# Handing z and the triangular-solve coefficients to the second scan of a GLA / Gated-DeltaNet trunk: store order, buffer places and z staging

## The chip, the cores and the metric

The kernel runs on one core of a Trainium2 chip. The metric is the device time of one execution in microseconds, the median of several runs. The profile is of one execution; its times count from its first instruction. Engines: PE (TensorE), DVE (VectorE), ACT (ScalarE), POOL (GpSimd), SP (SyncE, which here only issues DMAs). ACT issues some DMAs too, on a queue of its own.

## The reference

Two layers over 16 meta tokens and 1024 tokens, width 1024, in float32: first gated linear attention (GLA), then Gated DeltaNet (GDN). The change lies in the second one only:

```python
qkv = jax.nn.silu(causal_depthwise_conv(qkv, conv_w))          # 8 heads, q/k 128 wide, v 256 wide
q, k = l2_norm(q) * GDN_DK ** -0.5, l2_norm(k)
beta = sigmoid(beta_logit);  g = cumsum(log_a)                 # per chunk of 64 tokens (meta: 16)
m = where(strict, (kb @ k.T) * decay_mat, 0)                   # kb = k * beta
u, w = split(triangular_solve(I + m, [v * beta, kb * exp(g)]))
a_qk = (q @ k.T) * decay_mat
def step(s, (q_c, k_c, u_c, w_c, a_c, tot)):                   # one chunk after the other
    v_new = u_c - w_c @ s
    o = q_c @ s + a_c @ v_new
    s = s * tot + k_c.T @ v_new
out = h + (rms_norm(o, head_norm) * silu(z)) @ w_out           # z = rms_norm(h) @ w_z
```

## The kernel before, in words

GDN has two parts, each written once per engine: `gdn_in` (F) and `gdn_scan` (B). The engines run their own instruction streams and meet through semaphores.

**gdn_in** projects q, k, v tile by tile, then z: 32 tiles of 128 tokens x 512 columns, in four column groups of eight token tiles; `F.tiles` is 24, the number of z tiles ahead of the last group. Every z tile ends in a PSUM bank, ACT applies silu and copies it to a staging place in SBUF (`z_out`, L2423; counted by `ni_zev`), and a DMA stores it to DRAM (`store_z`, L2043). There are four staging places. Tiles 0 to 23 use all four in turn, tiles 24 to 31 alternate between places 1 and 2 (`z_slot`, L1871). Before a place is written again, `z_stored` waits for its last store. For tiles 16 to 25 ACT itself issues the stores, between its other work. Under the z products DVE inverts the 64x64 triangular matrices of all 128 (head, chunk) pairs, one pair to a partition, in the tile `sc`. It ends with `weigh` (L2617): a multiplication by beta, in place. The matrix and the masked scores of a pair lie together, 64 x 128 floats or 32 KB on its partition; the tensor of them all is `gdn_ua`, 4 MB in DRAM. The small one for the meta tokens is `gdn_uam`. Partition 16h+c holds head h, chunk c.

**gdn_scan** then goes through the 16 chunks in order. SP's queue loads what each needs: `ua` (coefficients), `kt` (keys), `kq` (keys and queries), `ek` (their decays), `v`, `og` (z), and the rows of the output weight `w_out` (`load_rows`). On PE, `meta` comes first: two small products with 10 or 6 z products between them (`fill`), so that PE has work while other engines answer. The z products of tiles 26 to 31 are this filling through chunks 0 to 3; after that the output projection is. `meta` begins only when `ni_zev` shows 26 z tiles evacuated, since its products use banks of tiles 24 and 25 (L2973).

In a chunk PE does k@s and q@s (L3011, L3016), waits for `ua`, multiplies (L3025), waits for the copies `vn` of ACT and DVE and for `ns_kdec`, the keys weighed by POOL (`weighed`, L3263), then updates the state (L3044) and reads out (L2999). The state `St` is held in SBUF. POOL's `decayed` (L3258) multiplies `kq` by `ek`.

**Order on SP's queue at the hand-over (L2033 to L2039, L2897 to L2910).** SP waits for `ni_u` at 4, stores `gdn_uam` and the whole of `gdn_ua`, loads the meta inputs, `kt` of chunks 0 and 1, waits until all of `gdn_ua` is in DRAM, loads `ua` of chunk 0, then `ek` of chunk 1, two rows of `w_out`, z of chunks 0 and 1, three more rows, and enters the loop over chunks.

**Places.** The scan's buffers stand one behind the other from word 4192 of the arena (`behind`). `sc`, from which `gdn_ua` is stored, covers words 4192 to 12384. What lies in there may be written only when the store is complete. Before, these are `St`, `oT_hi`, `oT_lo` and `og`; `vn`, `kt`, `ua` and `h` lie behind.

Of the kernel before, what the change touches and what calls it, by code (L numbers as in the profile page):

```python
# [111 lines left out]
def bc(ap, shape):  # L112
    return ap.broadcast_to(shape)
# [1687 lines left out]
def gdn_in(S, E, T, A, H, bank, w_in):  # L1801
# [8 lines left out]
    if True:  # L1810
# [60 lines left out]
        def z_slot(k):  # L1871

            return k % 4 if k < G3 * TT else 1 + k % 2

        def z_stored(eng, k):

            if k < G3 * TT:
                eng.wait_ge(S(f"ni_z_out{k % 4}"), 16 * (k // 4 + 1))
            else:
                eng.wait_ge(S(f"ni_zl_out{k % 2}"), 16 * ((k - G3 * TT) // 2 + 1))  # L1880

# [20 lines left out]
        def sync(sp, ahead):  # L1902
# [132 lines left out]
            sp.wait_ge(S("ni_dec_in"), 16 + 16 * NH)  # L2035
            sp.wait_ge(S("ni_u"), 4)
            sp.dma_start(T.gdn_uam, m_rows).then_inc(S("ni_uam_out"), 16)
            sp.dma_start(T.gdn_ua, sc[:, 0:2 * C * C].rearrange("p (j x) -> p j x", x=2 * C)).then_inc(S("ni_ua_out"), 16)

        def store_z(sp, k):  # L2040
            sp.wait_ge(S("ni_zev"), k + 1)
            grp, t = k // TT, k % TT
            sp.dma_start(T.gdn_z[t * P:(t + 1) * P, :].rearrange("t (p x) -> t p x", p=2)[:, :, grp * NDV:(grp + 1) * NDV],  # L2043
                         zs[z_slot(k)].rearrange("t (p x) -> t p x", p=2))\
              .then_inc(S(f"ni_z_out{k % 4}" if k < G3 * TT else f"ni_zl_out{k % 2}"), 16)

# [366 lines left out]
        def z_out(act, k):  # L2413
            act.wait_ge(S("ni_zdone"), k + 1)
            if k < 4:
                act.wait_ge(S("ni_vtr"), 3 * (NV // P))
            elif k < G3 * TT:
                z_stored(act, k - 4)
            elif k < G3 * TT + 2:
                z_stored(act, G3 * TT - 4 + z_slot(k))  # L2420
            else:
                z_stored(act, k - 2)
            act.activation(zs[z_slot(k)], z_bank(k), ACT.Silu).then_inc(S("ni_zev"), 1)  # L2423

        def gpsimd(pool):
# [12 lines left out]
            def meta_systems():  # L2438
# [25 lines left out]
        def vector(dve):  # L2464
# [154 lines left out]
            def weigh():  # L2619

                beta = gs[:, 1, :].rearrange("p (j o) -> p j o", o=1)
                dve.wait_ge(S("ni_inv"), steps(C))
                for r, c in ((slice(0, 32), slice(0, C)), (slice(32, C), slice(32, C))):
                    dve.tensor_tensor(sc_rows[:, r, 0, c], sc_rows[:, r, 0, c],
                                      bc(beta[:, r, :], [P, 32, c.stop - c.start]), ALU.mult).then_inc(S("ni_u"), 1)
                dve.wait_ge(S("ni_minv"), steps(NMETA))
                dve.tensor_tensor(m_rows, m_rows, bc(m_g[:, 1, :].rearrange("p (j o) -> p j o", o=1),
                                                     [NH, NMETA, NMETA]), ALU.mult).then_inc(S("ni_u"), 2)

            def steps(size):  # L2630

                n, s = 0, 2
                while 2 * s <= size:
                    n += 2 * (2 * s - 1) if s <= 8 else size // (2 * s) * (1 + 4 * (s // (4 if s == 32 else s // 2)))
                    s *= 2
                return n

# [69 lines left out]
def gdn_scan(S, T, A, bank, F, w_out, head_norm, out_norm, out):  # L2707
# [5 lines left out]
    if True:  # L2713
# [10 lines left out]
        behind.end = ahead.end  # L2724
        St = behind.take([P, NH, NDV])
        oT_hi = behind.take([P, KO, P], F32R)
        oT_lo = behind.take([P, KO, P], F32R)
        kq_at, ek_at, St_at = 0, 2 * NH * 2 * C, ahead.end
        last_hi = A.at(St_at, [P, KO, P], F32R)
        last_lo = [A.at(n, [P, KO // 2, P], F32R) for n in (kq_at, ek_at)]  # L2730
        og = [behind.take([P, HP, NDV]) for n in range(2)]
        vn = behind.take([P, HP, NDV])
        kt = [behind.take([P, HP, NDK]) for n in range(2)]
        ua = [behind.take([P, HP, 2, C]) for n in range(2)]
        h = [behind.take([P, D]) for n in range(2)]
        junk = T.hn_hi_f32[:, :, D:TP]
# [66 lines left out]
        def sync(sp):  # L2803
# [45 lines left out]

            def load_meta():  # L2850
                for p in range(2):
                    sp.dma_start(um[RM[p], :, :], T.gdn_uam.rearrange("(h p) j i -> p j h i", p=2)[p])\
                      .then_inc(S("ns_in_m"), 16)
                tokens(sp, vm, T.gdn_v, 0, NMETA, RM, S("ns_in_m"))
                keys(ktm, 0, NMETA, RM, S("ns_in_m"))

# [8 lines left out]
            def chunk(m):  # L2865
# [19 lines left out]
                if m == 2:  # L2885
                    for k in range(F.tiles + TT - 2, F.tiles + TT):
                        F.z_stored(sp, k)
                    load_rows(14, 15)
# [18 lines left out]
            for k in range(F.tiles - 4, F.tiles + 1):  # L2907
                F.z_stored(sp, k)
# [158 lines left out]
        def scalar(act):  # L3067
# [53 lines left out]
            def chunk(m):  # L3121
# [36 lines left out]
        def vector(dve):  # L3158
# [38 lines left out]
            def chunk(m):  # L3197
# [56 lines left out]
        def gpsimd(pool):  # L3254
# [190 lines left out]
```

## Time and profile before

| | us |
|---|---|
| Median of 3 runs | 1464.18 |
| Lowest and highest run | 1459.64, 1467.25 |
| Profiled execution: span from first to last instruction | 1462.2 |
| PE busy in it | 1425.5 (97%) |
| DVE, ACT, POOL busy | 762.5, 461.6, 419.0 |

The profiled execution has no clocked time of its own beside its span; the median of the runs is 2.0 us above the span. PE is busy nearly all the time, so the time is PE's work, its gaps, and the stretches in which its clock is granted at half. The rows further down show one such place, where z hands over to the second scan, from about 1070 to 1120 us.

### The profile page before, as it was taken

What the parts mean: (1) busy time and instruction counts of PE and PEld (TensorE: products, weight loads), DVE (VectorE), ACT (ScalarE), POOL (GpSimd) and SP (SyncE); (2) the same over time, 40 slices, a digit from 0 to 9 for tenths busy, and PEclk for the clock granted to TensorE, in tenths of its full rate; (3) what the DMA queues carried; (4) which work ended last, traced back from release to release, by engine and by line L of the source; (5) the groups of instructions that cost most, each with busy time, mean ns of one, the idle gap of its engine ahead of it and who ended that gap; (6) DMA issues with size and microseconds to landing.
All of it is one profiled execution on the core that took longest, in us unless ns stands there. A gap on an engine that the chain in (4) does not pass through costs nothing.

```text
span 1462.2 us, 21408 instructions
## 1 busy us (share of the span) xinstructions
PE 1425.5 (97%) x8458; PEld 1198.3 (82%) x8458; DVE 762.5 (52%) x937; ACT 461.6 (32%) x957; POOL 419.0 (29%) x358
## 2 busy tenths in 40 slices
PE   7999999999999999999999999999989999999997
PEld 5777799978888888999999999978867767777776
DVE  5223622234444356645645698789944654444442
ACT  4332731133222243333344533421232631111121
POOL 3212043442101121212211167243442441222210
PEclk9999999999999999999999999999999999999999
DMA  5521244476444224444454222336368895555530
GB/s 193 175 87 36 80 131 147 146 254 209 158 159 163 75 58 116 128 107 111 112 155 160 84 80 74 92 92 178 115 210 231 247 233 146 148 148 159 166 87 29
DMA packets 213918, 200.35 MB, mean 137 GB/s; under 512 B 62873, under 2 KB 177065, under 8 KB 213570
## 3 DMA queue, kind: packets, MB, share of 16 engines
q1 hardware_dynamic: 207234, 187.53, 43.0%
q10 hardware_dynamic: 6592, 11.54, 2.9%
q8 instruction: 64, 1.05, 0.3%
q14 instruction: 28, 0.23, 0.1%
HBM read 131.93 MB, written 67.09 MB: 136 GB/s over the span
## 4 chain that ended last, share of the span: by engine, by line
PE 53%; DVE 6%; ACT 2%; DMA 2%; issue 1%; SPq 1%; DVEq 0%; POOLq 0%; ACTq 0%; POOL 0%
PE banks L2157 17%; PE banks L2955 12%; PE banks L2224 12%; DVE gdn L2476 4%; PE banks L2051 2%; PE banks L3044 2%; PE banks L3011 2%; PE banks L3016 2%; PE banks L2075 1%; PE banks L3025 1%; DMA gdn<-gdn_v 1%; PE banks L2999 1%; DMA gdn_z<-gdn 1%; PE banks L2968 1%; ACT gdn L2302 1%
## 5 line engine op out<-in xcount | busy, mean ns | idle before, releaser
L2157 PE MATMUL banks<-hn_hi,gdn 128*128 128x352 f32 x1488 | 300.5, 327 | 0.0
L2157 PEld LDWEIGHTS banks<-hn_hi,gdn 128*128 128x128 f32 x1488 | 242.1, 188 | 4.8 <-issue 3.1
L2476 DVE SCALAR_TENSOR_TENSOR gdn<-gdn,conv_taps,gdn 128x1040 f32<-128x1040 f32 x96 | 175.9, 1832 | 13.6 <-ACT gdn L2288 10.8
L882 PE MATMUL banks<-gdn,hn_hi 128*128 128x512 f32 x528 | 168.1, 400 | 4.0 <-POOL gdn L604 3.1
L2224 PE MATMUL banks<-gdn,hn_hi 128*128 128x512 f32 x512 | 163.8, 400 | 1.8 <-ACT gdn L2423 1.4
L2428 POOL TENSOR_TENSOR gdn<-gdn,gdn 128x1024 fp32r<-128x1024 f32 x31 | 87.1, 2810 | 270.3 <-ACT gdn L2263 270.3
L2157 PE MATMUL banks<-hn_lo,gdn 128*128 128x352 f32 x744 | 158.2, 321 | 0.0
L2157 PEld LDWEIGHTS banks<-hn_lo,gdn 128*128 128x128 f32 x744 | 125.6, 188 | 0.0
L882 PEld LDWEIGHTS banks<-gdn,hn_hi 128*128 128x128 f32 x528 | 99.2, 190 | 28.8 <-ACT gdn L434 3.9
L2224 PEld LDWEIGHTS banks<-gdn,hn_hi 128*128 128x128 f32 x512 | 96.2, 190 | 29.1 <-issue 3.1
L882 PE MATMUL banks<-gdn,hn_lo 128*128 128x512 f32 x264 | 104.5, 396 | 0.0
L2224 PE MATMUL banks<-gdn,hn_lo 128*128 128x512 f32 x256 | 102.7, 401 | 0.0
L2955 PE MATMUL banks<-gdn,gdn 128*128 128x512 f32 x384 | 95.5, 397 | 1.4 <-DVE gdn L3170 1.2
L2433 POOL TENSOR_TENSOR gdn<-gdn,gdn 128x512 fp32r<-128x512 f32 x32 | 63.3, 1983 | 101.9 <-ACT gdn L2274 101.9
L1269 PE MATMUL banks<-gdn,gdn 128*128 128x512 f32 x384 | 91.7, 397 | 0.0
L2955 PEld LDWEIGHTS banks<-gdn,gdn 128*128 128x128 f32 x384 | 70.3, 188 | 24.4 <-issue 8.6
L1269 PEld LDWEIGHTS banks<-gdn,gdn 128*128 128x128 f32 x384 | 71.5, 188 | 16.6
L2955 PE MATMUL banks<-hn_hi,gdn 128*128 128x512 f32 x256 | 74.6, 398 | 0.0
L2302 ACT ACTIVATE gdn<-gdn 128x1040 f32<-128x1040 f32 x32 | 34.3, 1073 | 123.7 <-DVE gdn L2476 123.7
L3267 POOL TENSOR_SCALAR gdn<-gdn 128x4 f32<-128x4 f32 (+1 forms) x23 | 4.4, 192 | 238.4 <-ACT hn_hi_f L3143 198.5
L942 PE MATMUL banks<-hn_hi,gdn 128*128 128x344 f32 (+1 forms) x384 | 72.6, 322 | 0.0
L3220 DVE SCALAR_TENSOR_TENSOR gdn<-gdn,gdn_decb,banks 128x256 f32<-128x256 f32 x120 | 48.3, 476 | 30.3 <-PE banks L3044 30.3
(315 smaller groups left out, 2286.4 us busy)
## 6 DMA issues: line engine op xcount, KB each, us to landing
gdn<-in_gdn_w_in SPq DMA_DIRECT2D x32, 512.0 KB, 4.1
gdn<-in_x SPq DMA_DIRECT2D x16, 512.0 KB, 4.1
gdn<-in_gla_w_in SPq DMA_DIRECT2D x32, 256.0 KB, 4.7
gdn_kq<-gdn SPq DMA_DIRECT2D x16, 512.0 KB, 3.8
gdn_v<-gdn SPq DMA_DIRECT2D x16, 512.0 KB, 3.5
gdn<-in_gdn_w_in SPq DMA_DIRECT2D x32, 256.0 KB, 4.8
gdn<-gdn_kq SPq DMA_DIRECT2D x16, 512.0 KB, 3.7
gdn<-gdn_ek SPq DMA_DIRECT2D x16, 512.0 KB, 5.8
```

What stands on the lines that cost most here:

```text
L882: mm = pe.matmul(out_bank(g, u, i), h_[:, kt, k], piece_of(w_, q), start=(kt == 0 and e == 0), stop=(kt == KT - 1 and e == 2))
L942: mm = pe.matmul(bank[n % 2 * 3 + b][:, 0:m], w_[:, kt, :], h_[:, kt, PAD + s:PAD + s + m], start=(kt == 0 and e == 0), stop=(kt == KT - 1 ...
L1269: mm = pe.matmul(pY[:, n, :], o[:, kt, :], w[:, kt, n * 512:(n + 1) * 512], start=(k == 0), stop=(k == 3 * KT - 1))
L2051: mm = pe.transpose(bank[:, c, :], src[:, s:s + P], T.eye)
L2157: last = pe.matmul(a[:, b, 0:m], w[n % 2][:, kt, :], x[:, kt, PAD + s:PAD + s + m], start=(kt == 0 and e == 0), stop=(kt == KT - 1 and e = ...
L2224: mm = pe.matmul(z_bank(grp * TT + t), x[:, kt, P + t * P:P + (t + 1) * P], z_half(w, p_), start=(kt == 0 and e == 0), stop=(kt == KT - 1 ...
L2302: act.activation(dst, cv[:, :], ACT.Silu).then_inc(S("ni_silu"), 1)
L2428: pool.tensor_tensor(lo[n % 2][:, :, :], st_of(n)[:, :, :], hi[n % 2][:, :, :].bitcast(F32), ALU.subtract).then_inc(S("ni_wlo"), 1)
L2433: pool.tensor_tensor(z_half(lo, p_), z_half(st, p_), z_half(hi, p_).bitcast(F32), ALU.subtract).then_inc(S("ni_zlo"), 1)
L2476: dve.scalar_tensor_tensor(cv[:, :], xs[:, tap:tap + L], T.cw[:, tap, t:t + 1], cv[:, :], ALU.mult, ALU.add).then_inc(S("ni_conv"), 1)
L2955: mm = pe.matmul(pY[half].rearrange("p (a b) -> p a b", b=P), o, w_[:, 4 * half:4 * half + 4, :], start=(i == 0), stop=(i == n - 1))
L3220: dve.scalar_tensor_tensor(St[:, hd, :], St[:, hd, :], T.decb[:, hd, m:m + 1], pS[rnd][p][:, a, :], ALU.mult, ALU.add).then_inc(S("ns_su"), 1)
```

## The change

Four edits, all at the hand-over:

1. **Store.** `gdn_ua` is no longer stored by one DMA of 128 partitions. After beta is multiplied in, two DMAs store chunks 0 and 1 (`FIRST = 2`), each of 8 partitions 16 apart. The remaining 14 chunks of each head are stored by `store_ua`, eight DMAs of 14 neighbouring partitions, after `ua` of chunk 0 has been loaded. The meta coefficients are weighed by POOL at the end of its inversion (`ni_um`) and no longer by DVE, and are stored as soon as SP gets there.
2. **Buffers.** `oT_hi`, `oT_lo`, `og`, `h[0]` and `kt` now lie within the words of `sc`; `St`, `vn`, `ua` and `h[1]` behind them. So `kt` is loaded only when all of `gdn_ua` is stored, and the meta inputs (in `h[1]` and `ua[1]`) need no store to be complete, except their coefficients.
3. **Waits.** ACT's wait for the whole store now stands behind its meta copy and ahead of chunk 0. DVE's wait is gone. POOL does the meta keys ahead of `decayed(0)`.
4. **z staging.** All 32 tiles use the four places in turn, so every tile waits for the store four tiles back.

```diff
@@ sync of gdn_in
-            sp.wait_ge(S("ni_u"), 4)
+            sp.wait_ge(S("ni_um"), 1)
             sp.dma_start(T.gdn_uam, m_rows).then_inc(S("ni_uam_out"), 16)
-            sp.dma_start(T.gdn_ua, sc[:, 0:2 * C * C].rearrange("p (j x) -> p j x", x=2 * C)).then_inc(S("ni_ua_out"), 16)
+            sp.wait_ge(S("ni_u"), 2)
+            for c in range(FIRST):
+                sp.dma_start(T.gdn_ua[c::NCH], sc_x[c::NCH]).then_inc(S("ni_ua_out"), 16)
+        def store_ua(sp):
+            for h in range(NH):
+                rows = slice(h * NCH + FIRST, (h + 1) * NCH)
+                sp.dma_start(T.gdn_ua[rows], sc_x[rows]).then_inc(S("ni_ua_out"), 16)
@@ z staging
-            return k % 4 if k < G3 * TT else 1 + k % 2
+            return k % 4
@@ z_out
-            elif k < G3 * TT:
+            else:
                 z_stored(act, k - 4)
-            elif k < G3 * TT + 2:
-                z_stored(act, G3 * TT - 4 + z_slot(k))
-            else:
-                z_stored(act, k - 2)
@@ gpsimd of gdn_in, at the end of meta_systems (removed from DVE's weigh)
+                pool.wait_ge(S("ni_minv"), steps(NMETA))
+                pool.tensor_tensor(m_rows, m_rows, bc(m_g[:, 1, :]...), ALU.mult).then_inc(S("ni_um"), 1)
@@ buffers of gdn_scan
-        St = behind.take([P, NH, NDV])
         oT_hi = behind.take([P, KO, P], F32R)
         oT_lo = behind.take([P, KO, P], F32R)
+        og = [behind.take([P, HP, NDV]) for n in range(2)]
+        h = [behind.take([P, D])]
+        kt = [behind.take([P, HP, NDK]) for n in range(2)]
+        assert behind.end == FRONT + 2 * C * C
+        St = behind.take([P, NH, NDV])
-        og = [behind.take([P, HP, NDV]) for n in range(2)]
         vn = behind.take([P, HP, NDV])
-        kt = [behind.take([P, HP, NDK]) for n in range(2)]
         ua = [behind.take([P, HP, 2, C]) for n in range(2)]
-        h = [behind.take([P, D]) for n in range(2)]
+        h.append(behind.take([P, D]))
@@ sync of gdn_scan
-            sp.wait_ge(S("ni_uam_out"), 16)
             load_meta()
-            load_kt(0)
-            load_kt(1)
-            sp.wait_ge(S("ni_ua_out"), 16)
+            sp.wait_ge(S("ni_ua_out"), F.ua_first)
             load_ua(0)
+            F.store_ua(sp)
             load_ek(1)
             for n in range(2):
                 sp.wait_ge(S(("ni_zhi", "ni_zlo")[n]), KT * F.tiles // TT + 4)
             load_rows(0, 1)
+            sp.wait_ge(S("ni_ua_out"), F.ua_all)
+            load_kt(0)
+            load_kt(1)
@@ scalar of gdn_scan
-            act.wait_ge(S("ni_ua_out"), 16)
             act.wait_ge(S("ns_mv"), 1)
             act.activation(vn[RM[0], :, :], pK[RM[0], :, :], ACT.Copy).then_inc(S("ns_mvn"), 1)
+            act.wait_ge(S("ni_ua_out"), F.ua_all)
@@ vector of gdn_scan
-            dve.wait_ge(S("ni_ua_out"), 16)
             dve.wait_ge(S("ns_mv"), 1)
```

On SP's queue at the hand-over stand, before the change (`gdn_ua` is the coefficients' tensor in DRAM, `gdn_4547` is `sc`, `gdn_4584` and `gdn_4585` are `kt`, `gdn_4586` is `ua` of chunk 0):

```order
L2037 DMA gdn_uam<-gdn_4559 8x256
L2038 DMA gdn_ua<-gdn_4547 128x8192
L2852 DMA gdn_4571<-gdn_uam 16x4x16 x2
L2791 DMA gdn_4589<-gdn_v 16x1024 x2
L2828 DMA gdn_4587<-gdn_k 16x512 x2
L2828 DMA gdn_4584<-gdn_k 64x512 x2
L2828 DMA gdn_4585<-gdn_k 64x512 x2
L2819 DMA gdn_4586<-gdn_ua 64x2x128
```

The whole store is the second entry, and the keys of both chunks stand ahead of the first load of coefficients. After the change SP's queue has, at the same place (`gdn_4580` and `gdn_4581` are now `kt`, `gdn_4587` is `ua` of chunk 0, `gdn_4606` and `gdn_4607` are rows of `w_out`):

```order
L2039 DMA gdn_ua<-gdn_4547 8x8192 x2
L2797 DMA gdn_4589<-gdn_v 16x1024 x2
L2834 DMA gdn_4588<-gdn_k 16x512 x2
L2861 DMA gdn_4571<-gdn_uam 16x4x16 x2
L2825 DMA gdn_4587<-gdn_ua 64x2x128
...
L2045 DMA gdn_ua<-gdn_4547 14x8192 x8
L2816 DMA gdn_4569<-gdn_ek 128x1024
L2866 DMA gdn_4606<-in_gdn_w_out 128x1024
L2866 DMA gdn_4607<-in_gdn_w_out 128x1024
L2834 DMA gdn_4580<-gdn_k 64x512 x2
```

The keys of chunk 0 have moved behind eight stores of 14 partitions, a decay load and two weight rows. On POOL, where z ends and the scan begins, stood before (`gdn_kd2m` weighs the meta keys, `gdn_kd` the keys of a chunk):

```order
L2433 TENSOR_TENSOR gdn_4542<-gdn_4546,gdn_4538 128x512
L3258 TENSOR_TENSOR gdn_4567<-gdn_4567,gdn_4569 128x1024
L3301 TENSOR_TENSOR gdn_4587<-gdn_4587,gdn_kd2m 16x512 x2
L3263 TENSOR_TENSOR gdn_4584<-gdn_4584,gdn_kd 128x512
L3258 TENSOR_TENSOR gdn_4568<-gdn_4568,gdn_4569 128x1024
```

and on POOL now:

```order
L2444 TENSOR_TENSOR gdn_4542<-gdn_4546,gdn_4538 128x512
L3306 TENSOR_TENSOR gdn_4588<-gdn_4588,gdn_kd2m 16x512 x2
L3265 TENSOR_TENSOR gdn_4567<-gdn_4567,gdn_4569 128x1024
L3270 TENSOR_TENSOR gdn_4580<-gdn_4580,gdn_kd 128x512
L3265 TENSOR_TENSOR gdn_4568<-gdn_4568,gdn_4569 128x1024
```

The meta keys and the first `decayed` have changed places; the weighing of chunk 0's keys still stands ahead of the second `decayed`.

## Rows read from the trace of the kernel before

**Rows 1.** The page, busy time of PE.

```profile
PE 1425.5 (97%) x8458; PEld 1198.3 (82%) x8458; DVE 762.5 (52%) x937; ACT 461.6 (32%) x957; POOL 419.0 (29%) x358
```

**Rows 2.** Stretches: us, busy (instructions) per engine, granted clock, DMA share, GB/s.

```profile
1088.20:1094.20 6.00, 2.09 (x11) 1.11 (x14) 0.00 (x0) 2.39 (x4) 3.35 (x4) 1.00 1.07 340
1094.40:1101.10 6.70, 6.70 (x30) 4.14 (x22) 1.22 (x1) 1.01 (x1) 1.18 (x1) 0.50 0.93 272
...
142.90:145.10 2.20, 0.04 (x1) 0.03 (x1) 0.00 (x0) 2.07 (x4) 1.41 (x2) 1.00 0.04 15
145.40:148.70 3.30, 3.30 (x9) 2.64 (x8) 0.00 (x0) 3.27 (x4) 0.80 (x1) 0.50 0.45 164
```

**Rows 3.** Timeline of PE: start, us, engine, line, operation, [idle before <- releaser].

```profile
1087.83 0.40 PE L2224 MATMUL banks<-gdn,hn_lo 128*128 128x512 f32 x1
...
1094.06 1.74 PE L2976 MATMUL banks<-gdn,gdn 16*16 16x256 f32 x16 [2.52 <-ACT gdn L2423]
...
1112.22 1.09 PE L3025 MATMUL banks<-gdn,gdn 64*64 64x256 f32 x16
...
1115.32 2.00 PE L3044 MATMUL banks<-gdn,gdn 64*128 64x256 f32 x16
```

**Rows 4.** Timeline of ACT and of its DMA queue (ACTq).

```profile
1083.41 0.52 ACTq L2043 DMA_DIRECT2D gdn_z<-gdn  x1
...
1088.65 0.60 ACT L2423 ACTIVATE gdn<-banks 128x512 f32<-128x512 f32 x1 [4.04 <-DMA gdn_z<-gdn]
1089.28 0.54 ACTq L2043 DMA_DIRECT2D gdn_z<-gdn  x1
1089.92 0.60 ACT L2423 ACTIVATE gdn<-banks 128x512 f32<-128x512 f32 x1 [0.67 <-DMA gdn_z<-gdn]
...
1093.41 0.60 ACT L2423 ACTIVATE gdn<-banks 128x512 f32<-128x512 f32 x1 [1.25 <-DMA gdn_z<-gdn]
```

**Rows 5.** DMA queues from 1077.8 to 1086: packets, MB, share of 16 engines.

```profile
q1 hardware_dynamic: 96, 3.15, 94.6%
q10 hardware_dynamic: 32, 0.03, 1.1%
```

**Rows 6.** DMA issues: number, KB each, us to landing; 1073 to 1076, then 1060 to 1130.

```profile
gdn_z<-gdn ACTq DMA_DIRECT2D x2, 256.0 KB, 2.6
...
gdn_ua<-gdn SPq DMA_DIRECT2D x1, 4096.0 KB, 12.0
gdn_z<-gdn ACTq DMA_DIRECT2D x12, 256.0 KB, 7.6
```

**Rows 7.** Timeline of SP's queue at the hand-over.

```profile
1075.01 0.33 SPq L2038 DMA_DIRECT2D gdn_ua<-gdn  x1
...
1097.99 10.01 SPq L2859 DMA_DIRECT2D hn_lo_f<-in_gdn_w_out  x3
```

**Rows 8.** Timeline of POOL and of DVE at the hand-over.

```profile
1086.06 2.39 POOL L3258 TENSOR_TENSOR gdn<-gdn,gdn 128x1024 f32<-128x1024 f32 x1
1089.36 2.14 POOL L3301 TENSOR_TENSOR gdn<-gdn,gdn_kd2m 16x512 f32<-16x512 f32 x2 [0.92 <-DMA gdn<-gdn_k]
1091.58 1.05 POOL L3263 TENSOR_TENSOR gdn<-gdn,gdn_kd 128x512 f32<-128x512 f32 x1
...
1073.07 1.52 DVE L2627 TENSOR_TENSOR gdn<-gdn,gdn 8x256 f32<-8x256 f32 x1
```

**Rows 9.** Stretches with DMAs over 128 partitions, then over 64, and their issues.

```profile
1256.80:1258.80 2.00, 2.00 (x21) 1.23 (x21) 0.69 (x1) 0.60 (x1) 0.00 (x0) 1.00 1.01 416
1260.60:1261.40 0.80, 0.80 (x10) 0.73 (x8) 0.20 (x1) 0.00 (x0) 0.00 (x0) 1.00 0.95 225
...
1258.08 1.09 SPq L2791 DMA_DIRECT2D gdn<-gdn_v  x2
...
650.50:651.00 0.50, 0.50 (x5) 0.50 (x4) 0.00 (x0) 0.00 (x0) 0.00 (x0) 1.00 0.90 180
...
645.11 4.72 SPq L1947 DMA_DIRECT2D gdn_sc<-gdn  x4
```

More of the change, by code:

```diff
@@ L1840, in gdn_in @@
         sc_rows = sc[:, 0:2 * C * C].rearrange("p (j w i) -> p j w i", w=2, i=C)
+        sc_x = sc[:, 0:2 * C * C].rearrange("p (j x) -> p j x", x=2 * C)
+        FIRST = 2
         assert early.end == AL_AT
@@ L1871, in z_slot @@
         def z_slot(k):
-            return k % 4 if k < G3 * TT else 1 + k % 2
+            return k % 4
         def z_stored(eng, k):
-            if k < G3 * TT:
-                eng.wait_ge(S(f"ni_z_out{k % 4}"), 16 * (k // 4 + 1))
-            else:
-                eng.wait_ge(S(f"ni_zl_out{k % 2}"), 16 * ((k - G3 * TT) // 2 + 1))
+            eng.wait_ge(S(f"ni_z_out{k % 4}"), 16 * (k // 4 + 1))
         def z_half(bufs, p_):
@@ L2044, in store_z @@
                          zs[z_slot(k)].rearrange("t (p x) -> t p x", p=2))\
-              .then_inc(S(f"ni_z_out{k % 4}" if k < G3 * TT else f"ni_zl_out{k % 2}"), 16)
+              .then_inc(S(f"ni_z_out{k % 4}"), 16)
         def tensor(pe):
@@ L2416, in z_out, with steps @@
                 act.wait_ge(S("ni_vtr"), 3 * (NV // P))
-            elif k < G3 * TT:
+            else:
                 z_stored(act, k - 4)
-            elif k < G3 * TT + 2:
-                z_stored(act, G3 * TT - 4 + z_slot(k))
-            else:
-                z_stored(act, k - 2)
             act.activation(zs[z_slot(k)], z_bank(k), ACT.Silu).then_inc(S("ni_zev"), 1)
+        def steps(size):
+            n, s = 0, 2
+            while 2 * s <= size:
+                n += 2 * (2 * s - 1) if s <= 8 else size // (2 * s) * (1 + 4 * (s // (4 if s == 32 else s // 2)))
+                s *= 2
+            return n
         def gpsimd(pool):
@@ L2450, in meta_systems @@
                 yield from invert(pool, S("ni_minv"), m_sc[:, :], NMETA, NMETA, m_ct[:, :], m_tt[:, :], m_d[:, :])
+                pool.wait_ge(S("ni_minv"), steps(NMETA))
+                pool.tensor_tensor(m_rows, m_rows, bc(m_g[:, 1, :].rearrange("p (j o) -> p j o", o=1),
+                                                      [NH, NMETA, NMETA]), ALU.mult).then_inc(S("ni_um"), 1)
             inverse = meta_systems()
@@ L2625, in weigh @@
                                       bc(beta[:, r, :], [P, 32, c.stop - c.start]), ALU.mult).then_inc(S("ni_u"), 1)
[L2626 to L2636, printed above, removed]
             dve.memset(xs[:, 0:CONV - 1], 0.0).then_inc(S("ni_xs_zero"), 1)
@@ L2685, in gdn_in @@
         F.sync, F.tensor, F.scalar, F.gpsimd, F.vector = sync, tensor, scalar, gpsimd, vector
+        F.store_ua, F.ua_first, F.ua_all = store_ua, 16 * FIRST, 16 * (FIRST + NH)
         F.store_z, F.z_stored, F.z_out, F.z_last_group, F.tiles = store_z, z_stored, z_out, z_last_group, G3 * TT
@@ L2724, in gdn_scan @@
         behind.end = ahead.end
-        St = behind.take([P, NH, NDV])
         oT_hi = behind.take([P, KO, P], F32R)
         oT_lo = behind.take([P, KO, P], F32R)
-        kq_at, ek_at, St_at = 0, 2 * NH * 2 * C, ahead.end
+        og = [behind.take([P, HP, NDV]) for n in range(2)]
+        h = [behind.take([P, D])]
+        kt = [behind.take([P, HP, NDK]) for n in range(2)]
+        assert behind.end == FRONT + 2 * C * C
+        kq_at, ek_at, St_at = 0, 2 * NH * 2 * C, behind.end
+        St = behind.take([P, NH, NDV])
         last_hi = A.at(St_at, [P, KO, P], F32R)
         last_lo = [A.at(n, [P, KO // 2, P], F32R) for n in (kq_at, ek_at)]
-        og = [behind.take([P, HP, NDV]) for n in range(2)]
         vn = behind.take([P, HP, NDV])
-        kt = [behind.take([P, HP, NDK]) for n in range(2)]
         ua = [behind.take([P, HP, 2, C]) for n in range(2)]
-        h = [behind.take([P, D]) for n in range(2)]
+        h.append(behind.take([P, D]))
         junk = T.hn_hi_f32[:, :, D:TP]
@@ L2850, in load_meta @@
             def load_meta():
+                tokens(sp, vm, T.gdn_v, 0, NMETA, RM, S("ns_in_m"))
+                keys(ktm, 0, NMETA, RM, S("ns_in_m"))
+                sp.wait_ge(S("ni_uam_out"), 16)
                 for p in range(2):
@@ L2853, in load_meta @@
                       .then_inc(S("ns_in_m"), 16)
-                tokens(sp, vm, T.gdn_v, 0, NMETA, RM, S("ns_in_m"))
-                keys(ktm, 0, NMETA, RM, S("ns_in_m"))
             def load_w(kk):
@@ L2885, in chunk @@
                 if m == 2:
-                    for k in range(F.tiles + TT - 2, F.tiles + TT):
+                    for k in range(F.tiles + TT - 4, F.tiles + TT):
                         F.z_stored(sp, k)
@@ L3295, in gpsimd @@
             pool.wait_ge(S("ni_zlo"), KT * F.tiles // TT + KT)
-            decayed(0)
-            pool.wait_ge(S("ns_kqd"), 1)
             pool.wait_ge(S("ns_in_m"), 96)
@@ L3303, in gpsimd @@
             pool.wait_ge(S("ns_mkd"), 2)
+            decayed(0)
+            pool.wait_ge(S("ns_kqd"), 1)
             weighed(0)
```

## The prediction, made before the changed kernel was run

> **What bounds the kernel now.** I read the page first: PE is busy for 1425.5 of 1462.2 us [rows 1], so only a PE gap, PE work or PE clock can move the time. The change adds no PE work. I then read the stretches around the hand-over, since every edited line acts there. From 1088.2 to 1094.2 PE is busy for 2.09 of 6.00 us, and behind that, from 1094.4 to 1101.1, its granted clock is 0.50, the lower of its two levels [rows 2]. So the gap costs 3.9 us, and the slow stretch of 6.7 us holds work that takes half as long at the full clock, 3.35 us. The hand-over thus gives away 7.2 us in all.
>
> Who makes the gap? PE's timeline: the first meta product waits 2.52 us for ACT's z evacuation [rows 3]. ACT's timeline: that evacuation (1093.41), and the one at 1088.65 which waited 4.04 us, wait for stores of z [rows 4]. Why are the stores late? A z store lands in 2.6 us in a quiet stretch and in 7.6 us here, and the store of `gdn_ua`, 4 MB, takes 12.0 us from its issue at 1075.01 [rows 6, 7]. In its middle SP's queue moves 3.15 MB in 96 packets and ACT's queue 0.03 MB in 32 [rows 5]: the big store goes in packets of about 33 KB, the z stores in packets of about 1 KB, and while both wait they seem to alternate by packet. So three z stores of 256 KB starve behind one big one.
>
> **The change part by part.**
>
> *DVE's meta multiplication goes to POOL.* 1.52 us [rows 8] leave the path to the store; the first stores can be issued at 1073.3, against 1075.0. POOL does it ahead of the z weights, in a stretch where it waits for ACT. Nothing on PE's path.
>
> *z staging.* Tile 25 waited for the store of tile 22 (issued 1089.28) and now waits for that of tile 21 (issued 1083.41) [rows 4]. With stores at 2.6 us none is waited for. PE finishes tile 25 at 1088.2 [rows 3]; ACT's evacuations then follow each other every 1.27 us (1088.65 to 1089.92), so tile 25 is out at 1090.2, against 1094.0. Meta on PE starts 3.8 us earlier, and PE's own gap is 0.5 us. An idle 2.2 us at 143 was followed by the lower clock too [rows 2]; after 0.5 us I expect none. Gain to this point: 3.8 + 3.4 = 7.2 us, if the meta inputs are there. They no longer stand behind 4 MB, so I count them as there.
>
> *First stores.* Two DMAs of 8 partitions, 512 KB. Bounds for their rate are those of the next item: 2 to 15 us; I take 5. They end about 1080. Then `ua` of chunk 0: six DMAs of about 0.6 us (two loads take 1.09 [rows 9]) bring SP to 1084. It is needed by PE at L3025, about 1105. Hidden, even at 15 us.
>
> *The rest of the store, eight DMAs of 14 neighbouring partitions, 3.67 MB.* This is the term on which all hangs. Before, 4 MB from 128 partitions took 12.0 us. The trace has no large DMA on so few partitions. It has the same kind of load over 128 and over 64 partitions, with the DMA engines equally busy: 416 GB/s (decays) against 225 GB/s (the two loads of v) [rows 9]. Stores out of SBUF show it less cleanly: 180 GB/s when the 64-partition score stores, in small packets, are alone [rows 9]. So the rate falls when half the partitions are touched, though the DMA engines count as busy. For 14 partitions the bounds are: 225 GB/s, if nothing more is lost below 64 partitions: 3.67 MB in 16 us; and in proportion to partitions, 225 x 14/64 = 49 GB/s: 75 us. If only packets per engine counted, it would be 11 us: the old store's 128 packets over 16 engines took 12.0 less some 1.5 us to start, 1.3 us each, and each engine has eight of them again. Two halvings lie between 64 and 14 partitions, and whether each costs the full factor is open; I take the geometric middle of 49 and 225, 105 GB/s, hence 35 us. Begun at 1085.3 it ends at 1120.3.
>
> The Trainium skill, page "SBUF — State Buffer", section "Door 1: The DMA port swizzle (why `[64,N]` ≈ `[32,N]`)", says that DMAs reach SBUF through 16 ports of about 27 GB/s and that neighbouring partitions share them by fours; 16 neighbouring ones reach four ports, about 109 GB/s. By that rule the store would take 34 us. The trace agrees at 64 partitions (eight ports, 218 GB/s by the page, 225 here); for 14 no run here shows it.
>
> *What waits for the end of that store.* SP waits for all of it before it loads `kt` of chunk 0; ACT waits for it ahead of chunk 0. Behind SP's wait stand the z loads and the weight rows 2 to 4, then `ua` of chunk 1. In the DMA queue ahead of `kt` lie 1.57 MB (`ek`, two weight rows): at 272 to 416 GB/s [rows 2, 9] 4 to 6 us, I take 5. With issue 0.6 and landing 1.5 `kt` is there at 1127.4, and POOL's weighing, 1.05 us [rows 8], makes it 1128.5. PE needs it at L3044, where before it was at 1115.3 [rows 3]. So PE is at L3044 13.2 us later than before. It would have been there at 1108.2: it idles for some 20 us. ACT's wait ends earlier, at 1121, and is covered.
>
> *Clock.* After such a gap the lower clock is likely again. Before, it lasted 3.4 us (at 145) and 6.7 us (at 1094) [rows 2], half of which is lost: 1.7 to 3.4 us, and none if it stays up; I take 2.5.
>
> *Backlog.* While the store crawls, other loads stand behind it. Before, 340 and 272 GB/s flowed in these stretches [rows 2]. z for chunks 0 and 1, three weight rows, `ua`, `kq`, `ek` and `v` come 10 us later against PE than before, and SP already took 10.0 us to issue those three rows [rows 7]. `v` of chunk 1 had the least slack. 0 to 6 us, I take 2.
>
> *POOL's new order* puts 2.39 us [rows 8] of `decayed(0)` behind the meta keys: PE gets these earlier and the other still long before it needs it. Nothing.
>
> **Sum.** +13.2 + 2.5 + 2 = +17.7 us on a span of 1462.2: 1479.9. The runs' median is 2.0 us above the span, so I add 2: **1482 us**. At the low bound of 16 us, with nothing for clock and backlog, it is 1458, which is rival B's end. If four neighbours share one path, eight rounds of four packets at 1.3 us are 42 us, and with the upper ends of clock and backlog that is 1494. The case's own range is 1471 to 1494.
>
> **Rivals.**
>
> *A. The few partitions don't matter: faster.* The packets of 33 KB go at the old store's pace on 14 engines: 11 us, over at 1096. `kt` comes at 1104, ahead of PE at 1108. The 7.2 us stay: 1457. For it: reads from SBUF below 128 partitions are shown only by the 180 GB/s row, whose packets are small. Against: the fall from 416 to 225 GB/s [rows 9].
>
> *B. Partly: no change.* The store takes 16 to 26 us, as with 225 to 140 GB/s. `kt` is there between 1109 and 1119, and PE reaches L3044 between 6 us earlier and 4 us later than before, less or more the clock. 1458 to 1470, middle 1464. For it: the 225 GB/s row is the nearest one that the trace has.
>
> *C. In proportion to partitions: much slower.* 49 GB/s, 75 us: `kt` at 1168, and with clock and backlog 1462 + 53 + 5 + 2 = 1522. For it: 416 and 225 GB/s alone can't tell it from my case. Against: in the old store each packet of 33 KB came from one partition in 1.3 us, 25 GB/s, where this rival allows a partition 3.5. So a limit must lie on groups of neighbours.
>
> *D. The change doesn't do what it says:* the starving of ACT's queue continues, since the rest of the store still begins at 1085, ahead of tiles 24 and 25. The store of tile 21, issued at 1083.4, then may miss the gap. With 1.24 us packets this costs under 2 us in A; in my case PE waits for `kt` anyway. It changes a rival by a little, so it has no chance of its own.
>
> **Chances.** My case 0.62, C 0.03, B 0.18, A 0.17. What a measurement of this kernel tells from no change is about 0.5%, 7.3 us: slower by more than that 0.65 (mine and C), within it 0.22 (B and a quarter of A), faster 0.13 (the rest of A). A's 1457 lies right at the edge. The range reaches down to hold A and B and up to my case's own end: 1456 to 1494.
>
> **What would show it.** Right: eight stores whose landings lie 20 to 40 us behind their issue; a DMA rate near 105 GB/s from 1087 to 1120 with the DMA engines counted busy; PE idle for 15 to 25 us ahead of L3052 (today's L3044), released by POOL's weighing behind a DMA of keys; a granted clock of 0.50 behind it. The gain would still be seen: meta on PE at 1090 with a gap under 1 us and no slow clock there. Wrong: the stores over by 1097, and chunk 0 without a wait; or a stall of over 40 us (C).

## The result, and the profile of the changed kernel

The changed kernel takes 1474.84 us (median of 6 runs, 1472.8 to 1480.48), the kernel before 1464.01 (6 runs beside them). The ratio is 1.0082, with a 95% interval of 1.0067 to 1.0097: slower. The medians differ by 10.8 us. The forecast was 1482 us, slower, with a range of 1456 to 1494. The direction and the mechanism came out as forecast; most terms of the sum were taken too large. The range held no change and a small gain too, so that the time lies in it says little; PE's gap and what released it say more.

The page first. PE's busy time has hardly moved: 1423.3 us against 1425.5 [rows 1], in a span of 1471.0 against 1462.2. So the loss is idle time.

```profile
PE 1423.3 (97%) x8458; PEld 1197.8 (81%) x8458; DVE 757.0 (51%) x936; ACT 461.8 (31%) x957; POOL 417.4 (28%) x359
```

The table of PE's waits (line that waits, what it waits for, us in total, times, longest) has one new row, at its top:

```profile
PE banks L3052 <- POOL gdn L3270: 14.8, 1, 14.8
```

PE's timeline from the hand-over on. These are all its gaps above 0.5 us from 1085 to 1190; the columns are those of [rows 3], which shows three of these places before (L2984 was L2976, L3033 was L3025, L3052 was L3044).

```profile
1087.47 1.06 PE L2984 MATMUL banks<-gdn,gdn 16*16 16x256 f32 x16
...
1092.12 2.00 PE L2994 MATMUL banks<-gdn,gdn 16*128 16x256 f32 x16 [1.05 <-ACT gdn L3157]
...
1103.63 1.09 PE L3033 MATMUL banks<-gdn,gdn 64*64 64x256 f32 x16
...
1121.64 3.79 PE L3052 MATMUL banks<-gdn,gdn 64*128 64x256 f32 x16 [14.85 <-POOL gdn L3270]
...
1142.79 1.09 PE L3033 MATMUL banks<-gdn,gdn 64*64 64x256 f32 x16 [0.82 <-DVE gdn L3209]
```

The first meta product has no bracket: it waits for nothing, where before it waited 2.52 us. The gap of 14.85 us has come 34 us later. What made it is read backwards, from POOL to SP. POOL's weighing of chunk 0's keys (L3270) waited for the load of the keys, and SP issued that load only at 1114.72, since it stands behind the end of the store. ACT waits for the same store and is let go in the same moment:

```profile
1120.44 1.05 POOL L3270 TENSOR_TENSOR gdn<-gdn,gdn_kd 128x512 f32<-128x512 f32 x1 [31.70 <-DMA gdn<-gdn_k]
...
1071.10 1.31 SPq L2039 DMA_DIRECT2D gdn_ua<-gdn  x2
...
1084.74 20.99 SPq L2045 DMA_DIRECT2D gdn_ua<-gdn  x8
1105.79 2.48 SPq L2816 DMA_DIRECT2D gdn<-gdn_ek  x1
...
1114.72 2.59 SPq L2834 DMA_DIRECT2D gdn<-gdn_k  x4
...
1114.72 0.60 ACT L3139 ACTIVATE gdn<-banks 128x512 f32<-128x512 f32 x1 [22.75 <-DMA gdn_ua<-gdn]
```

So the rest of the store ran from 1084.7 to 1114.7: 30.0 us for 3.67 MB, 122 GB/s, against 12.0 us for the whole 4 MB before [rows 6]. The stretches (columns as in [rows 2]) show the second cost:

```profile
1108.00:1114.60 6.60, 0.00 (x0) 0.00 (x0) 0.00 (x0) 0.00 (x0) 0.00 (x0) 0.58 0.58 148
1121.60:1126.00 4.40, 4.36 (x24) 3.24 (x28) 2.19 (x6) 0.00 (x0) 2.20 (x1) 0.50 1.07 235
1126.00:1130.00 4.00, 4.00 (x30) 2.93 (x23) 1.28 (x4) 2.72 (x9) 1.41 (x3) 0.99 1.17 278
```

PE begins again at granted clock 0.50, the lower of its two levels, and keeps it for 4.4 us: 2.2 us lost.

One thing must be cleared away before the spans are compared. The same matmul of the last z group stands at 1076.86 before and at 1074.78 after, so the changed kernel's profiled execution came to the hand-over 2.08 us early. The edits can't do that: the two executions are apart by 2.2 us already at 182 us, long before anything that was edited. Most of it comes from a short stretch of 3.3 us at half clock at 145 us in before's execution [rows 2], which cost 1.65 us and which after's had not:

```profile
145.40:148.70 3.30, 3.30 (x15) 2.65 (x15) 0.66 (x1) 3.27 (x4) 0.16 (x1) 1.00 0.31 114
```

With these 2.1 us put back, the spans differ by 8.8 + 2.1 = 10.9 us, and the medians by 10.8.

### The profile page after: what moved, and what is told of

It reads as the page before. It is cut to its first block, busy times and chain, and to the rows that moved or that the text cites. A ratio compares the mean times of both kernels' runs of the same rounds, so it can differ in the third digit from the quotient of the medians.

```text
span 1471.0 us, 21416 instructions
## 1 busy us (share of the span) xinstructions
PE 1423.3 (97%) x8458; PEld 1197.8 (81%) x8458; DVE 757.0 (51%) x936; ACT 461.8 (31%) x957; POOL 417.4 (28%) x359
## 3 DMA queue, kind: packets, MB, share of 16 engines
q8 instruction: 64, 1.05, 0.3%
## 4 chain that ended last, share of the span: by engine, by line
PE 43%; DVE 14%; SPq 3%; ACT 2%; DMA 1%; issue 1%; DVEq 0%; POOLq 0%; POOL 0%; ACTq 0%
PE banks L2164 17%; PE banks L2963 13%; DVE gdn L2490 4%; DVE gdn L1681 2%; PE banks L2058 2%; DVE gdn L1685 2%; DVE gdn L1671 2%; DVE gdn L1668 2%; PE banks L3052 2%; PE banks L3019 2%; PE banks L2231 2%; PE banks L3024 2%; SPq L2045 1%; PE banks L2082 1%; PE banks L3033 1%; PE banks L2976 1%
## 5 line engine op out<-in xcount | busy, mean ns | idle before, releaser
L2309 ACT ACTIVATE gdn<-gdn 128x1040 f32<-128x1040 f32 x32 | 34.3, 1073 | 124.0 <-DVE gdn L2490 124.0
```

Of the source, the lines that this page charges most:

```text
L2309: act.activation(dst, cv[:, :], ACT.Silu).then_inc(S("ni_silu"), 1)
```

## Experiments

The theory on record: the store is slow because each of its DMAs touches few, neighbouring partitions; it holds the keys of chunk 0, and that is the loss. The rivals: it is slow because of the bytes in each packet, the number of DMAs, or the number of partitions in each; or the loss comes from the new order of loads and buffers.

**1. The slow store taken out of the changed kernel.** The first two chunks get a tensor of their own, and the rest leaves as one DMA of all 128 partitions (it stores 0.5 MB twice).

```diff
-            for h in range(NH):
-                rows = slice(h * NCH + FIRST, (h + 1) * NCH)
-                sp.dma_start(T.gdn_ua[rows], sc_x[rows]).then_inc(S("ni_ua_out"), 16)
+            sp.dma_start(T.gdn_ua, sc_x).then_inc(S("ni_ua_out"), 16)
```

> The changed kernel with one thing different: the first two chunks' coefficients go to a DRAM tensor of their own, and the rest is stored by one DMA over all 128 partitions (4 MB, chunks 0 and 1 a second time) where eight DMAs of 14 partitions stood. Theory (few neighbouring partitions make the store slow): although 0.5 MB more is written, the store takes 11 to 13 us in place of some 28, the keys of chunk 0 are in before PE wants them, the 14.9 us gap ahead of chunk 0's state update is gone, and the time falls by 10 to 20 us, to 1455 to 1462. Rival (the delay is the later start of the store and the order on the queue, not its shape): the keys still come late, and the time stays at 1470 to 1476.

Measured: 1462.91 us, ratio to before 0.9992 [0.9979, 1.0005]. The loss is gone, with everything else of the change in place. But the 7.2 us of the hand-over aren't won. PE's timeline has the places where they went:

```profile
1110.42 2.00 PE L3051 MATMUL banks<-gdn,gdn 64*128 64x256 f32 x16 [1.76 <-POOL gdn L3269]
...
1131.32 1.17 PE L3032 MATMUL banks<-gdn,gdn 64*64 64x256 f32 x16 [2.68 <-DVE gdn L3208]
...
1175.88 1.09 PE L3032 MATMUL banks<-gdn,gdn 64*64 64x256 f32 x16 [0.66 <-DVE gdn L3208]
```

The same chain in small: the store is issued at 1087.69, the keys behind its end at 1101.85, and they come 1.76 us too late. Then `v` (which DVE's L3208 waits for) is late for chunks 1 and 3. These gaps are 5.1 us, of which the one at chunk 3 was there before too, with 0.47 us. So even with a fast store the change only moves the wait.

**2. The shape of the store alone, in the kernel before.** Here nothing but the shape of the 4 MB store is edited. First three shapes:

```diff
-            sp.dma_start(T.gdn_ua, sc[:, 0:2 * C * C].rearrange("p (j x) -> p j x", x=2 * C)).then_inc(S("ni_ua_out"), 16)
+            for h in range(NH):        # eight DMAs of 16 neighbours
+                rows = slice(h * NCH, (h + 1) * NCH)
+                sp.dma_start(T.gdn_ua[rows], sc_x[rows]).then_inc(S("ni_ua_out"), 16)
...
+            for r in range(4):         # four DMAs of 32 neighbours
+                rows = slice(32 * r, 32 * r + 32)
...
+            for r in range(4):         # four DMAs of every fourth partition
+                rows = slice(r, P, 4)
```

> The kernel before with its one store of 128 partitions cut into eight of 16 neighbouring partitions, at the same place in the queue. Theory: the store lasts 28 to 35 us in place of 12, the loads of coefficients behind it begin at about 1105 in place of 1089, and the time rises by 8 to 20 us. Rival (the shape costs nothing, only the place in the queue does): 1464, with the store done in 12 to 14 us.

> The kernel before with its store cut into four DMAs of 32 neighbouring partitions. Theory (groups of neighbours share a path): half of the paths, so the store lasts 19 to 22 us, and the time rises by 4 to 10 us. Rival (only 14 or 16 partitions are too few): the store lasts 12 to 14 us and the time is that of before.

> The kernel before with its store cut into four DMAs of 32 partitions, every fourth partition. Theory (neighbouring partitions share a path to the DMA engines by fours): every fourth partition touches all paths, so the store lasts 12 to 14 us and the time is that of before, 1462 to 1466. Rival (the number of partitions of a DMA sets its rate, wherever they lie): 20 us or more for the store, and 1468 to 1474.

Measured: 16 neighbours 1481.32 us, 1.0126 [1.0104, 1.0148]; 32 neighbours 1474.45 us, 1.0067 [1.0042, 1.0092]; every fourth 1463.0 us, 0.9990 [0.9969, 1.0010]. The last two have the same number of DMAs, of partitions in each and of bytes in each packet; they differ only in which partitions stand together, and by 11 us. With 32 neighbours PE waits for a z evacuation, which waits 12.11 us for a z store that stands beside the big store in the DMA engines:

```profile
1099.56 1.22 PE L2227 MATMUL banks<-gdn,hn_hi 128*128 128x512 f32 x2 [9.61 <-ACT gdn L2426]
```

How the 32 neighbours look in the DMA queues (columns as in [rows 5]; 8.2 us in the middle of the store, as there):

```profile
q1 hardware_dynamic: 64, 1.57, 95.2%
```

Before, the same 8.2 us carried 3.15 MB in 96 packets at a share of 94.6% [rows 5]. Half the bytes, and the engines count as just as busy. That row alone would mislead a reader: a share of 95% doesn't say that the DMA engines are the limit. With eight DMAs of 16 neighbours, PE's wait lies at the meta product, whose keys stand behind the store in that order:

```profile
1111.60 1.92 PE L2979 MATMUL banks<-gdn,gdn 16*16 16x256 f32 x16 [14.04 <-DMA gdn<-gdn_k]
```

**3. Which partitions share a path.** After the runs above I held that neighbours share by fours and nothing else counts. A DMA of one chunk, eight partitions 16 apart, touches eight groups of four, as 32 neighbours do. I put the changed kernel's store into that shape:

```diff
-            for h in range(NH):
-                rows = slice(h * NCH + FIRST, (h + 1) * NCH)
-                sp.dma_start(T.gdn_ua[rows], sc_x[rows]).then_inc(S("ni_ua_out"), 16)
+            for c in range(FIRST, NCH):
+                sp.dma_start(T.gdn_ua[c::NCH], sc_x[c::NCH]).then_inc(S("ni_ua_out"), 16)
```

> The changed kernel with one edit: the rest of the coefficients leaves in fourteen DMAs of 8 partitions that lie 16 apart (one for each chunk), in place of eight DMAs of 14 neighbours. Bytes, tensor, place in the program and the waits behind it are the same; each packet is still one partition's 32 KB. My theory: the rate is set by how many groups of four neighbours a DMA touches, not by how many partitions it has. A DMA here has 8 partitions but touches eight groups, one more reason less than before to queue on one path; 32 neighbours touch eight groups too, and there the whole 4 MB took about 22 us of queue time. So 3.67 MB leave in some 20 us (1085 to 1105), the keys are there near 1112, PE's gap ahead of the first chunk falls from 14.85 to 3 to 6 us, and the time is near 1465 (ratio to the kernel before 0.999 to 1.004). Rival 1: the count of partitions in a DMA sets the rate. 8 are fewer than 14, the rate falls to about 70 GB/s, the store takes some 50 us, the gap grows to 35 us, and the time is 1495. Rival 2: partitions 16 apart share a path as neighbours do; then two or four paths serve each DMA, the store takes 30 us or more, and the time is 1475 or above.

Measured: 1482.53 us, 1.0126 [1.0097, 1.0154], where I had expected 1465. My theory in that form fell. The gap grew to 25.15 us:

```profile
1130.68 3.79 PE L3051 MATMUL banks<-gdn,gdn 64*128 64x256 f32 x16 [25.15 <-POOL gdn L3269]
...
1084.61 30.87 SPq L2044 DMA_DIRECT2D gdn_ua<-gdn  x14
...
1123.04 0.60 ACT L3138 ACTIVATE gdn<-banks 128x512 f32<-128x512 f32 x1 [32.35 <-DMA gdn_ua<-gdn]
...
1108.00:1116.00 8.00, 0.00 (x0) 0.00 (x0) 0.00 (x0) 0.00 (x0) 0.00 (x0) 0.58 0.49 115
```

From 1084.6 to 1123.0 it is 38.4 us, 96 GB/s. A rival must be weighed here: a DMA of eight packets can keep no more than eight of the 16 DMA engines at work, and 0.49 is about eight. That alone doesn't make 38.4 us. By the old store's 1.3 us for a packet, fourteen rounds on eight engines would take some 18 us, an estimate; and in the 8.0 us of the last row 28 packets of 33 KB passed, so each took 2.2 us (0.49 x 16 x 8.0 / 28). So some partitions that lie far apart share a path too. The theory that I then formed, P: partitions 32 apart share one, those 64 apart don't, beside the neighbours by fours. It makes two statements that a count of groups of four (G) doesn't: 64 neighbours are no faster than 32, and 16 partitions 8 apart only as fast as 32 neighbours. Both in the kernel before:

```diff
+            for r in range(2):         # two DMAs of 64 neighbours
+                rows = slice(64 * r, 64 * r + 64)
...
+            for r in range(8):         # eight DMAs of 16 partitions, 8 apart
+                rows = slice(r, P, 8)
```

> The kernel before with its 4 MB store cut into two DMAs of 64 neighbouring partitions. Theory P (partitions 32 apart share a path, as do neighbours by fours, and partitions 64 apart don't): 64 neighbours reach no more paths than 32 do, eight of sixteen, so each of the two DMAs runs at half rate. The first load behind the store's end is issued some 25 us after the store, as with four DMAs of 32 neighbours (24.9 us), a z evacuation waits some 12 us and the ratio to the kernel before is near 1.007. Theory G (only groups of four neighbours count, and 64 partitions touch sixteen of them): full rate, the load 14 to 16 us after the store, ratio 0.998 to 1.001.

> The kernel before with its store cut into eight DMAs of 16 partitions that lie 8 apart. Theory P: partitions 8 apart that differ in 32 share a path, so 16 partitions reach eight paths, twice as many as 16 neighbours do and as many as 32 neighbours: half rate, the load behind the store's end some 25 us after its issue, ratio near 1.007 (with 16 neighbours it was 1.0126, with 32 of them 1.0067). Theory G: sixteen groups of four are touched, so full rate, 14 to 16 us, ratio 0.998 to 1.001. A rival by count of partitions: 16 as in the DMAs of 16 neighbours, ratio 1.0126.

Measured: 64 neighbours 1475.06 us, 1.0067 [1.0046, 1.0089]; 16 partitions 8 apart 1474.82 us, 1.0058 [1.0038, 1.0078]. Both are at P's ratio, and G's 1.000 is outside both intervals. The DMA queue in 8.2 us of the store (1074.6 to 1082.8), with 64 neighbours:

```profile
q1 hardware_dynamic: 48, 1.57, 94.9%
```

These are 48 packets of 33 KB. Each took 2.6 us (0.949 x 16 x 8.2 / 48); before, by the same working, it was 1.3 us (0.946 x 16 x 8.2 / 96) [rows 5]. So the DMA engines are counted busy with packets that take twice as long. SP's queue gives the store's time where the ratio can only suggest it: from the store's issue to that of the first `ua` load, which stands behind its end.

```profile
1072.24 1.13 SPq L2041 DMA_DIRECT2D gdn_ua<-gdn  x2
...
1096.75 0.63 SPq L2822 DMA_DIRECT2D gdn<-gdn_ua  x1
```

| shape of the store (kernel before) | groups of four in a DMA | paths by P | issue of store to first load behind it | issue of store to last landing |
|---|---|---|---|---|
| one DMA, 128 partitions | 32 | 16 | 14.1 us | 12.0 us |
| four, every fourth | 32 | 16 | 15.4 us | 11.9 us |
| two, 64 neighbours | 16 | 8 | 24.5 us | 23.2 us |
| four, 32 neighbours | 8 | 8 | 24.9 us | 22.9 us |
| eight, 8 apart | 16 | 8 | 29.9 us | 27.1 us |
| eight, 16 neighbours | 4 | 4 | 38.7 us | 35.6 us |

The fifth row is a partial miss: P said 25 us. In the eight-DMA kernels SP's own issues are held (18.90 us for the eight stores there, 22.30 with 16 neighbours), and the loads ahead of the first `ua` load too, so that the fourth column holds more than the store. The last column doesn't: it ends where the trace has the landing of the last store. By it the fifth row is still some 4 us above the two others with eight paths; why is open.

One thing no run here separates. In all these shapes partition and row of `gdn_ua` in DRAM go together, so a path shared by addresses in DRAM would look the same. For the side of SBUF speak the loads of [rows 9], whose DRAM layout is another: 225 GB/s over 64 partitions against 416 over 128. That is an argument from two other transfers, not a test.

The Trainium skill, page "SBUF — State Buffer", section "Door 1: The DMA port swizzle (why `[64,N]` ≈ `[32,N]`)", says that bits 4 to 2 and bit 6 of the partition's number choose the port, so that partitions 32 apart share one and partitions 64 apart don't. By that rule 14 or 16 neighbours, and eight partitions 16 apart, reach four ports, about 109 GB/s. The table agrees in its order, and the two stores of 3.67 MB lie on either side of that figure, with 122 and 96 GB/s from first issue to release.

**4. Packets of 4 KB, and the starving z stores.** The store as eight DMAs of all 128 partitions, 4 KB from each, in the kernel before.

```diff
+            for n in range(8):
+                j = slice(8 * n, 8 * n + 8)
+                sp.dma_start(T.gdn_ua[:, j, :], sc_x[:, j, :]).then_inc(S("ni_ua_out"), 16)
```

> The kernel before with its one store cut into eight over all 128 partitions, 4 KB of each partition instead of 32 KB. Theory (ACT's z stores starve since the two queues alternate by packet): packets of 4 KB let the z stores land in 3 to 5 us in place of 8 to 10; the 2.5 us and 1.1 us gaps of PE shrink below 1 us together, the clock stays up, and the time falls by 4 to 8 us. Rival (the z stores are slow because the DMA engines are busy, whatever the packets): landings stay near 8 us and the time at 1464.

Measured: 1461.75 us, 0.9994 [0.9978, 1.0009]. The queues in 8.2 us of the store:

```profile
q1 hardware_dynamic: 745, 2.70, 84.5%
q10 hardware_dynamic: 543, 0.52, 18.7%
```

ACT's queue now moves 543 packets, before it moved 32 [rows 5]: the z stores no longer stand still, as expected if the queues take turns by packet. The turns themselves are argued, not shown: 543 beside 745, and 32 beside 96, aren't one to one. A z store lands in 5.0 us in the median of the hand-over, against 7.6 [rows 6]. But PE gains nothing, and the 4 to 8 us that I expected didn't come:

```profile
1094.06 1.07 PE L2979 MATMUL banks<-gdn,gdn 16*16 16x256 f32 x16 [3.25 <-DMA gdn<-gdn_k]
...
1091.48 0.60 ACT L2426 ACTIVATE gdn<-banks 128x512 f32<-128x512 f32 x1 [3.62 <-DMA gdn_z<-gdn]
```

The longest wait for a z store is 3.62 us, before 4.04 [rows 4], and the meta keys, which stand behind the store in SP's queue, are what PE waits for last. The z stores got through, and it was worth nothing alone.

**5. What the other parts are worth.** Only the four z places, in the kernel before:

> The kernel before with the four z staging places alone. Theory: tile 25 waits for the store of tile 21 and not of tile 22, some 1 us less; since the store of tile 18 still starves, the gaps in PE remain, 3 us in all, and the lower clock too: 1462 to 1464. Rival (the staging places are what holds PE): PE starts the meta products at 1090.5, no slow clock, and the time falls by 5 to 7 us.

Measured: 1460.99 us, 0.9985 [0.9971, 0.9999], at most a small gain. PE's gap ahead of meta is 1.57 us against 2.52:

```profile
1091.25 1.07 PE L2969 MATMUL banks<-gdn,gdn 16*16 16x256 f32 x16 [1.57 <-ACT gdn L2416]
```

Then four z places with the meta inputs ahead of a store over all partitions, in eight DMAs of 4 KB packets and in one DMA of 32 KB packets. The first two chunks are not stored apart, and the buffers keep their places.

```diff
-            sp.wait_ge(S("ni_uam_out"), 16)
             load_meta()
+            F.store_ua(sp)
             load_kt(0)
```

> The kernel before with the parts of the change that can help and none of the split by chunks: four z staging places, meta coefficients weighed and stored early, meta inputs loaded ahead of the big store, POOL's meta keys first; buffers and the place of the keys' loads as before; the store in eight DMAs over all 128 partitions, 4 KB of each. Theory: meta's inputs and the z stores are both in time, PE's gaps at the hand-over fall from 3.9 us to about 0.5, no slow clock there: 1455 to 1459. Rival (PE's progress at the hand-over is given back by a later wait for v or weights, since the DMA engines are saturated up to 1120): PE starts meta at 1090 but waits later, and the time stays at 1460 to 1464.

> As the run before this one, but the big store in one DMA with 32 KB packets. Theory (queues alternate by packet): z stores issued during the store starve again, tile 22's evacuation waits some 4 us, PE's gaps are 1 to 2 us and the time lies 1 to 4 us above that run. Rival (packet size does not matter once the meta inputs are ahead): both times alike within 1 us.

Measured: 1461.74 us, 0.9978 [0.9962, 0.9995], and 1464.67 us, 0.9997 [0.9981, 1.0013]. For the first I had expected gaps of about 0.5 us and 1455 to 1459 us, and that was a miss: its time is the rival's. With 4 KB packets one PE gap above 0.5 us is left at the hand-over, of 3.41 us (all gaps there before: 3.9 us); with 32 KB ones there are two, 2.62 and 0.85 us. The intervals overlap, so that small packets help here is likely, not shown. Their gaps still wait for z, shown here with 4 KB packets:

```profile
1095.43 1.20 PE L2978 MATMUL banks<-gdn,gdn 16*16 16x256 f32 x16 [3.41 <-ACT gdn L2422]
...
1092.48 0.60 ACT L2422 ACTIVATE gdn<-banks 128x512 f32<-128x512 f32 x1 [3.69 <-DMA gdn_z<-gdn]
...
1094.78 0.60 ACT L2422 ACTIVATE gdn<-banks 128x512 f32<-128x512 f32 x1 [1.70 <-DMA gdn_z<-gdn]
```

These last two kernels are the nearest to what the change meant to win, and the better of them wins 0.2%: 3 us of the 7.2.

## Why the prediction was right, and which terms were off

**What bounds the kernel: right.** PE's busy time stayed, and only a gap and a clock moved the span.

**The hand-over's gain: right in kind, a little smaller.** No z evacuation waits for a store any more; ACT's timeline after has only PE as releaser there:

```profile
1085.48 0.60 ACT L2426 ACTIVATE gdn<-banks 128x512 f32<-128x512 f32 x1 [1.01 <-PE banks L2231]
...
1086.73 0.60 ACT L2426 ACTIVATE gdn<-banks 128x512 f32<-128x512 f32 x1 [0.65 <-PE banks L2231]
1087.36 3.55 ACTq L2050 DMA_DIRECT2D gdn_z<-gdn  x1
1090.96 1.01 ACT L3157 ACTIVATE gdn<-banks 16x1024 f32<-16x1024 f32 x1 [3.63 <-issue]
```

Meta began at 1087.47, with the 2.1 us put back 1089.6, forecast 1090. There was no slow clock behind it. One piece wasn't in the sum: the issue of the last z store holds ACT for 3.55 us, where others take about 0.5, and through L3157 PE waits 1.05 us at L2994. Without the big gap PE would have reached L3052 at 1121.64 - 14.85 = 1106.8, corrected 1108.9; forecast 1108.2. The gain up to there was 6.4 us, not 7.1.

**The rest of the store: the mis-sized term.** I took 105 GB/s, 35 us; it was 122 GB/s, 30.0 us. The geometric middle of two bounds was a guess at a mechanism that I had only half. Why it was more than the 96 GB/s of experiment 3, with four paths to a DMA in both, I can only argue: by P the blocks of two neighbouring heads lie on different paths, so two DMAs that overlap in the queue get more than four; in the shape of experiment 3 up to four DMAs in a row share theirs. No run shows the overlap alone.

**What stands behind the store: right in kind, 1.3 us too large.** From the end of the store to PE's start I had 8.2 us (1120.3 to 1128.5); it was 6.9 (1114.72 to 1121.64). With the store 5.0 us shorter and begun 1.5 us later (1086.8 corrected, forecast 1085.3), L3052 started 4.8 us earlier than forecast (1123.7 corrected, against 1128.5). The gap was thus 14.85 us, not some 20: just below the 15 to 25 us that I had named as the sign.

**Clock: right.** 2.2 us against 2.5. (The prediction gives the stretch at 145 us as 3.4 us; its row has 3.3, which changes nothing.)

**Backlog: too large.** 2 us taken, 0.82 us found (L3033, [0.82 <-DVE gdn L3209]), and before had 0.47 at that kind of place. DVE did wait 7.53 us for `v`, most of it beside PE's work.

**The sum.** +8.4 to the start of L3052 (1123.7 against 1115.32 [rows 3]), +2.2 clock, +0.3 for `v`: +10.9 us, as the corrected spans say. The forecast was +17.7. Of the 6.8 us between them 4.8 lie ahead of L3052 (5.0 in the store and 1.3 behind it, less 1.5 for its later start), and 2.0 in clock and backlog. The first stores and POOL's new order cost PE nothing, as forecast.

**A sign that was wrong.** I had said that the DMA engines would be counted busy from 1087 to 1120. They were so only in part: the share was 0.75 from 1087.0 to 1108.0, with ACT's z stores in it, and 0.58 from 1108.0 to 1114.6. With four blocks of 32 neighbours it was 95.2% (above), with the fourteen DMAs of experiment 3 it was 0.49. So the same shortage can show as a full share or as half a share, also because a DMA of few packets can't reach all engines; the bytes moved tell it in both.

**The rivals.** A (the few partitions don't matter) is refuted by every shape of neighbours, though the number of partitions in a DMA indeed doesn't count by itself: every fourth partition, 32 in a DMA, cost nothing. B (16 to 26 us) was nearer than I had it: the store took 30.0. C's 75 us fall with it; its reason, a fall with each halving, holds for paths and not for partitions: 12.0 us with 16 paths, 22.9 with 8, 35.6 with 4, so the second halving costs less than the full factor. D is refuted for z, and true in another sense: experiment 1 shows that the change doesn't bring its gain even with a fast store.

## What to carry to other kernels

Cut a large store along the free dimension or into every fourth partition, not into blocks of neighbouring ones: from issue to last landing the same 4 MB took 14.4 us in eight DMAs over all partitions, 11.9 us with every fourth and 22.9 us with 32 neighbours. Being strided isn't enough: 8 apart it was 27.1 us, and with 16 apart the 3.67 MB took 38.4 us. Before a transfer is split so that a part may go early, look up which loads wait for its last byte, for their wait is what the split sets. And price such a gain at the next late input: here, of 7.2 us of gap and slow clock, the variants with a fast store won 0 to 3 us, since each time another late input came next: the keys, `v` or z.

## What was not expected

A share of 95% of the DMA engines' time can go with half the bytes: 1.57 MB in 8.2 us for 32 or 64 neighbours against 3.15 MB [rows 5].

64 neighbouring partitions are no faster than 32 (23.2 and 22.9 us to the last landing), and eight partitions 16 apart are slower than 14 neighbours (38.4 against 30.0 us for the same 3.67 MB).

An issue of a DMA can hold its engine for long while large stores are under way (that its queue was full then is my reading, not shown): 20.99 us for eight stores on SP, and 3.55 us for one z store on ACT, which cost PE 1.05 us.

Short stretches at half clock, as the one at 145 us in the profiled execution before, are there in some executions and not in others. The one at 145 us cost 1.65 us; differences of that size between two spans need the medians.
